# First projections of a decoder layer as seven half-size products in place of eight, in three passes over the tokens

### What does this kernel compute?

```python
def rms_norm(x, g):
    x32 = x.astype(jnp.float32)
    y = x32 * lax.rsqrt(jnp.mean(x32 * x32, axis=-1, keepdims=True) + EPS)
    return (y * g.astype(jnp.float32)).astype(x.dtype)

def conv_layer(x, past, g_pre, w_in, w_conv, w_out, g_post):
    T = x.shape[1]
    h = rms_norm(x, g_pre)
    b_gate, c_gate, u_in, z = jnp.split(h @ w_in, 4, axis=-1)
    u = c_gate * u_in
    up = jnp.concatenate([past.astype(u.dtype), u], axis=1)
    y = b_gate * causal_short_conv(up, w_conv, T)
    out = (y * jax.nn.silu(z)) @ w_out
    return x + rms_norm(out, g_post), up[:, -(CONV_W - 1):]
```

### What was edited?

The 1,024 input features are cut into two halves of 512, the tokens of a pass into two halves of 342 to 344, and the two gates of a pair are the two halves of the output. A pair's product is then a 2x2 by 2x2 block product, which the change forms from seven products (Strassen's scheme in Winograd's order) in place of eight. A unit is one pair of gates for one block of 128 features in one pass over a third of the tokens: 7 steps x 4 x 3 matmuls, 48 units in all. The weights are loaded, summed and split anew in each of the three passes. POOL forms four weight sums of 128x512 in each unit and two of the seven low parts, DVE the other five, ACT the seven high parts. The token sums t1 to t4 are formed once in each pass, for the first one by DVE and POOL at the start, for the two later ones by POOL within the pass before; their 14 splits (seven operands, two halves each) stand in the last unit of the pass before and the first of the new one. Each step's PSUM bank is emptied by DVE (the first by ACT) with an addition to what came before; gating, scaling and taps then work on 684 to 688 columns at a time. The buffers of the output projection are placed anew, and its weights from the third on are split after the last unit.

In the diff, `weight_sum`, the first `weight_lo` and `token_sum` are POOL's; `step` is PE's; `weight_hi` and `snap` are ACT's; the last `weight_lo` and `evacuate` are DVE's. The first loop over units is that of POOL, the second that of DVE.

```diff
-CONV_CHUNK = 412
+HALF = (344, 342, 342)
+START = (0, 688, 1372)
+PASSES = 3
+WIDE = 688
...
+    UNITS = 2 * NF
+    TOTAL = PASSES * UNITS
+    KH = KT // 2
+    STEPS = 7
+    RING = 9
+    HI_AHEAD, LO_AHEAD = 6, 5
+    LAST = 2 * HALF[-1] - NS
+    BLOCK = {0: 0, 2: 2, 5: 3}
+    SUM = {1: 1, 3: 2, 4: 0, 6: 3}
+    MOVES = 6
+    BANKS = 6
+    POOL_LOW = (2, 5)
...
+        def unit(n):
+            return n // UNITS, n % UNITS // 2, n % 2
+        def bank(e):
+            h = HALF[e // STEPS // UNITS]
+            b = e % BANKS
+            return square[:, BANK * (b - 4):BANK * (b - 4) + h] if b >= 4 else x2[b // 2][:, b % 2, 0:h]
...
+        def token_source(p, j, k):
+            h = HALF[p]
+            if j in (1, 5):
+                return t2[:, 2 * k:2 * k + 2, 0:h]
+            if j == 4:
+                return t1[:, 2 * k:2 * k + 2, 0:h]
+            kh, n = {0: (0, 0), 2: (1, 0), 3: (0, 1), 6: (1, 1)}[j]
+            return two(x[:, kh], p, k, n)
+        def weight_source(e):
+            n, j = divmod(e, STEPS)
+            return raw[n % 2][:, BLOCK[j], :] if j in BLOCK else sums[SUM[j]][:]
...
+            def load_w(n):
+                p, i, half = unit(n)
+                if n >= 2:
+                    wait_low(sp, STEPS * (n - 1))
+                    sp.wait_ge(s_wsum, 4 * (n - 1))
+                sp.dma_start(raw[n % 2][:], w_in[i, half]).then_inc(s_raw[n % 2], 16)
...
+            def weight_sum(n, k):
+                one, other = ((raw[n % 2][:, 1, :], raw[n % 2][:, 3, :]), (sums[0][:], raw[n % 2][:, 0, :]),
+                              (raw[n % 2][:, 0, :], raw[n % 2][:, 1, :]), (raw[n % 2][:, 2, :], sums[1][:]))[k]
+                if k == 0:
+                    pool.wait_ge(s_raw[n % 2], 16 * (n // 2 + 1))
+                    pool.wait_ge(s_wsum, 4 * n)
+                if n > 0:
+                    is_low(pool, n - 1, (4, 1, 3, 6)[k])
+                if k in (1, 3):
+                    pool.wait_ge(s_wsum, 4 * n + (1, 2)[k // 2])
+                nc.gpsimd.tensor_tensor(sums[k][:], one, other, ALU.add if k == 0 else ALU.subtract)\
+                  .then_inc(s_wsum, 1)
+            def weight_lo(n, j):
+                e = STEPS * n + j
+                pool.wait_ge(s_whi, e + 1)
+                nc.gpsimd.tensor_tensor(flat(w_lo[e % RING]), weight_source(e), flat(w_hi[e % RING]).bitcast(F32),
+                                        ALU.subtract).then_inc(s_wlo_pool, 1)
...
+            def token_sum3(p, k):
+                for c in (k, 2 + k):
+                    pool.wait_ge(s_scaled, 8 * p + 2 * c + 2)
+                dst = two(x[:, 0], p, k, 1)
+                nc.gpsimd.tensor_tensor(dst, two(x[:, 1], p, k, 1), dst, ALU.subtract).then_inc(s_t3, 1)
+            def token_sum2(p, k):
+                pool.wait_ge(s_t3, 2 * p + k + 1)
+                pool.wait_ge(s_t[5], 2 * p)
+                nc.gpsimd.tensor_tensor(token_source(p, 1, k), two(x[:, 0], p, k, 1), two(x[:, 0], p, k, 0),
+                                        ALU.add).then_inc(s_t2, 1)
...
+            for n in range(TOTAL):
+                p, i, half = unit(n)
+                u = n % UNITS
+                ahead = p + 1 < PASSES
+                if n > 0:
+                    weight_lo(n, 5)
+                if n > 0 and half == 1:
+                    multiply_u(n - 1)
+                if n + 1 < TOTAL:
+                    weight_sum(n + 1, 0)
+                    weight_sum(n + 1, 1)
+                if p > 0 and u == 0:
                     for k in range(2):
+                        token_lo(p, 6, k)
+                if n > 2 and half == 0:
+                    scale_silu(n - 1)
+                if n + 1 < TOTAL:
+                    weight_sum(n + 1, 2)
+                    weight_lo(n + 1, 2)
+                    weight_sum(n + 1, 3)
+                if n == 1:
+                    for k in range(5):
+                        newton(0, k)
+                if n == 2:
+                    scale_silu(1)
+                if ahead and 4 <= u <= 6:
+                    add_squares(p + 1, u - 3)
+                if ahead and u == 7:
+                    fold_squares(p + 1)
+                if ahead and u == 8:
+                    for k in range(2):
+                        token_sum3(p + 1, k)
+                if ahead and u == 9:
+                    for k in range(2):
+                        token_sum2(p + 1, k)
+                if ahead and u == 10:
+                    for k in range(2):
+                        token_sum1(p + 1, k)
+                if ahead and u in (12, 13):
+                    for k in ((0, 1, 2), (3, 4))[u - 12]:
+                        newton(p + 1, k)
+                if ahead and u == UNITS - 1:
+                    for k in range(2):
+                        token_lo(p + 1, 2, k)
+                    for k in range(2):
+                        token_sum4(p + 1, k)
...
+            def step(n, j):
+                p, i, half = unit(n)
+                h = HALF[p]
+                e = STEPS * n + j
+                if n % UNITS == 0:
+                    pe.wait_ge(s_t[j], 2 * (p + 1))
+                is_low(pe, n, j)
+                if e >= BANKS:
+                    m, k = divmod(e - BANKS, STEPS)
+                    if k == 0:
+                        pe.wait_ge(s_s, m + 1)
+                    else:
+                        pe.wait_ge(s_ev, 6 * m + k)
+                out = bank(e)
+                hi, lo = w_hi[e % RING], w_lo[e % RING]
+                for k in range(KH):
+                    th, tl = t_hi[j][:, k, 0:h], t_lo[j][:, k, 0:h]
+                    nc.tensor.matmul(out, hi[:, k, :], th, start=k == 0, stop=False)
+                    nc.tensor.matmul(out, hi[:, k, :], tl, start=False, stop=False)
+                    last = nc.tensor.matmul(out, lo[:, k, :], th, start=False, stop=k == KH - 1)
+                last.then_inc(s_step, 1)
...
+            def weight_hi(e):
+                if e >= STEPS * TOTAL:
+                    return
+                n, j = divmod(e, STEPS)
+                if j in BLOCK:
+                    act.wait_ge(s_raw[n % 2], 16 * (n // 2 + 1))
                 else:
+                    act.wait_ge(s_wsum, 4 * n + SUM[j] + 1)
+                if e >= RING:
+                    act.wait_ge(s_step, e - RING + 1)
+                nc.scalar.activation(flat(w_hi[e % RING]), weight_source(e), ACT.Copy).then_inc(s_whi, 1)
...
+            def snap(n):
+                act.wait_ge(s_step, STEPS * n + 1)
+                if n > 0:
+                    act.wait_ge(s_ev, 6 * n - 4)
+                nc.scalar.activation(s_sb[:, 0:HALF[n // UNITS]], bank(STEPS * n), ACT.Copy).then_inc(s_s, 1)
...
+            def weight_lo(e):
+                if e >= STEPS * TOTAL or e % STEPS in POOL_LOW:
+                    return
+                dve.wait_ge(s_whi, e + 1)
+                nc.vector.tensor_tensor(flat(w_lo[e % RING]), weight_source(e), flat(w_hi[e % RING]).bitcast(F32),
+                                        ALU.subtract).then_inc(s_wlo, 1)
...
+            def evacuate(n, j):
+                h = HALF[n // UNITS]
+                m = n // 2
+                s, q, r, v = s_sb[:, 0:h], q_sb[:, 0:h], r_sb[:, 0:h], v_sb[:, 0:h]
+                out = bank(STEPS * n + j)
+                dve.wait_ge(s_step, STEPS * n + j + 1)
+                if j == 1:
+                    dve.wait_ge(s_s, n + 1)
+                    if n > 0:
+                        dve.wait_ge(s_ev, 6 * n - 2)
+                    nc.vector.tensor_tensor(q, out, s, ALU.add).then_inc(s_ev, 1)
+                if j == 2:
+                    if n % 2 == 0:
+                        dve.wait_ge(s_uc, m)
+                    elif m >= 2:
+                        dve.wait_ge(s_ystore[m % 2], 16 * (m // 2))
+                    nc.vector.tensor_tensor(first_gate(n, 0), out, s, ALU.add).then_inc(s_ev, 1)
+                if j == 3:
+                    dve.wait_ge(s_ev, 6 * n + 1)
+                    nc.vector.tensor_tensor(r, out, q, ALU.add).then_inc(s_ev, 1)
+                if j == 4:
+                    if n % 2 == 0:
+                        dve.wait_ge(s_tap2, m)
+                        dve.wait_ge(s_keep, m)
+                        if n >= UNITS * (PASSES - 1):
+                            dve.wait_ge(s_lastu, m - NF * (PASSES - 1))
+                    else:
+                        dve.wait_ge(s_y, m)
+                    dve.wait_ge(s_ev, 6 * n + 3)
+                    nc.vector.tensor_tensor(second_gate(n, 1), out, r, ALU.add)
+                    nc.vector.tensor_tensor(v, out, q, ALU.add).then_inc(s_ev, 1)
+                if j == 5:
+                    nc.vector.tensor_tensor(second_gate(n, 0), out, r, ALU.add).then_inc(s_ev, 1)
+                if j == 6:
+                    dve.wait_ge(s_ev, 6 * n + 4)
+                    nc.vector.tensor_tensor(first_gate(n, 1), out, v, ALU.add).then_inc(s_ev, 1)
...
+            for n in range(TOTAL):
```

(320 more changed lines are left out.)

684 lines of the change are left out of this document (288 added, 396 removed).

### What did one profiled run look like?

One profiled execution on the slowest core, in us unless ns is written; L12 is line 12 of the kernel. 1 busy time (PEld: TensorE's weight loads), 2 busy tenths in 40 slices (PEclk: granted clock), 3 DMA queues, 4 the chain that ended last, 5 costly groups with the idle time before them and its releaser, 6 DMA issues. The chain is left out here.

```text
span 2659.2 us, 37875 instructions
## 1 busy us (share of the span) xinstructions
PE 2556.5 (96%) x13998; PEld 2336.8 (88%) x13998; DVE 1224.2 (46%) x2519; ACT 856.6 (32%) x2096; POOL 592.4 (22%) x611
## 2 busy tenths in 40 slices
PE   7889999999999969999999999999999999899997
PEld 6789999999987748777899999998888889788885
DVE  6732222222233333211244545343566665688884
ACT  5421111111135533111000000002566566666662
POOL 1011111211112121111122222223222122243433
PEclk9999999999999989999999999999999999999998
DMA  5233232323255645494345454646776655644441
GB/s 205 68 118 112 76 111 86 117 76 108 87 169 166 189 147 158 142 284 145 97 109 123 107 129 100 142 95 191 247 257 210 223 191 184 213 139 160 156 152 66
DMA packets 278345, 389.11 MB, mean 146 GB/s; under 512 B 78536, under 2 KB 201184, under 8 KB 276688
## 3 DMA queue, kind: packets, MB, share of 16 engines
q1 hardware_dynamic: 273072, 343.58, 42.3%
q10 hardware_dynamic: 5152, 44.01, 5.2%
HBM read 267.86 MB, written 163.68 MB: 162 GB/s over the span
## 5 line engine op out<-in xcount | busy, mean ns | idle before, releaser
L301 PE MATMUL a_pair<-a_ht_hi,a_w_hi 128*128 128x412 f32 (+1 forms) x1280 | 453.0, 354 | 34.7 <-POOL a_w_lo L249 20.7
L303 PE MATMUL a_pair<-a_ht_hi,a_w_lo 128*128 128x412 f32 (+1 forms) x1280 | 450.9, 352 | 0.0
L302 PE MATMUL a_pair<-a_ht_lo,a_w_hi 128*128 128x412 f32 (+1 forms) x1280 | 450.8, 352 | 0.0
L1233 PE MATMUL p_pair<-p_ht_hi,p_q_hi 128*128 128x416 f32 (+1 forms) x960 | 336.0, 350 | 0.5 <-DVE p_turned L1367 0.4
L1234 PE MATMUL p_pair<-p_ht_lo,p_q_hi 128*128 128x416 f32 (+1 forms) x960 | 335.7, 350 | 0.0
L1235 PE MATMUL p_pair<-p_ht_hi,p_q_lo 128*128 128x416 f32 (+1 forms) x960 | 334.4, 348 | 0.0
L301 PEld LDWEIGHTS a_pair<-a_ht_hi,a_w_hi 128*128 128x128 f32 x1280 | 243.3, 190 | 43.5 <-issue 24.3
L302 PEld LDWEIGHTS a_pair<-a_ht_lo,a_w_hi 128*128 128x128 f32 x1280 | 243.8, 190 | 1.1
L303 PEld LDWEIGHTS a_pair<-a_ht_hi,a_w_lo 128*128 128x128 f32 x1280 | 243.3, 190 | 0.7
L1426 POOL TENSOR_TENSOR p_q_out<-p_q_out,p_turned 128x416 f32<-128x416 f32 (+1 forms) x120 | 142.3, 1202 | 397.6 <-DVE p_turned L1367 327.3
L1952 PE MATMUL p_pair<-g_w_hi,g_rows_hi 128*128 128x512 f32 (+1 forms) x520 | 220.4, 424 | 4.4 <-DVE g_rows_lo L2405 4.1
(11 more groups left out here) (215 smaller groups left out, 5108.5 us busy)
## 6 DMA issues: line engine op xcount, KB each, us to landing
out_cache_kv_g_sample<-cache_kv_g ACTq DMA_DIRECT2D x72, 410.0 KB, 3.7
p_table<-rope_columns SPq DMA_DIRECT2D x60, 416.0 KB, 3.2
scratch_q_tiles<-p_q_out SPq DMA_DIRECT2D x48, 512.0 KB, 5.7
g_q_raw<-scratch_q_tiles SPq DMA_DIRECT2D x48, 512.0 KB, 4.5
scratch_partial<-g_parts SPq DMA_DIRECT2D x32, 520.0 KB, 5.6
g_parts<-scratch_partial SPq DMA_DIRECT2D x32, 520.0 KB, 5.4
a_w_raw<-a_w_in SPq DMA_DIRECT2D x32, 512.0 KB, 4.4
g_rows_hi<-scratch_ht_tiles SPq DMA_DIRECT2D x29, 512.0 KB, 5.9
```

The lines of the kernel that those rows point to most:

```text
L301: nc.tensor.matmul(out, hi, ht_hi[:, k, cols], start=(k == 0), stop=False)
L302: nc.tensor.matmul(out, hi, ht_lo[:, k, cols], start=False, stop=False)
L303: last = nc.tensor.matmul(out, lo, ht_hi[:, k, cols], start=False, stop=(k == KT - 1))
L1233: nc.tensor.matmul(out, hi, ht_hi[:, k, cols], start=(k == 0), stop=False)
```

### How long did it take before?

| | before |
|---|---|
| median of 3 runs | 2657.29 us (2652.73 to 2660.18) |
| profiled execution, its own time | 2661.31 us |
| its span | 2659.2 us |
| PE busy | 2556.5 us (96%) |
| DVE / ACT / POOL busy | 1224.2 / 856.6 / 592.4 us |
| granted TensorE clock, mean | 0.984 of full speed |

### What was predicted before the run?

PE was taken to bound the stage before the output projection. Terms of 11 + 625 + 48 + 16 + 10 + 6 gave 716 us in place of 772, 56 less, so 2601 us, between 2562 and 2645.

### Did it help?

New time over old: 1.0307, so slower.

The kernel became slower: 2739.43 us (median of 4 runs, 2735.53 to 2742.7) against 2658.73 us before, a ratio of 1.0307 (95% interval 1.0284 to 1.0329). The profiled execution took 2735.53 us with a span of 2733.8 us, 74.6 us over that of before.

What follows compares the result with a forecast made beforehand.

Steps and rivals of the forecast that it cites:

- 4,032 matmuls without waits: Stage before the output projection: matmuls of 342 to 344 columns at 0.155 us each, 625 us in all.
- lost before 100 us: loading, first sums and splits: Start of the stage: 11 us of loading, then 48 us for the first unit's fill and low clock.
- pass boundaries: At each of two boundaries, ten extra token splits on DVE, about 0.85 us each, lose 8 us.
- DVE's hand-overs: Steady state: DVE's work fits only just with its hand-overs, so 10 us are charged for all units.
- weight splits at the end: After the last unit: the last weight splits come there and cost 6 us.
- PE bounds the stage before: Kernel before, away from the start: PE issues 537 matmuls in 100 us without idle time, at full clock.
- a matmul of 342 to 344 columns takes less in proportion: Changed stage: time goes with columns, so 0.186 us for about 411 columns becomes 0.155 us.
- the first unit pays for sums and splits in a row: Start: sums, squares and splits come in a row before its steps; fill and low clock cost 48 us.
- POOL needs 9.0 us and DVE 9.0 us in a unit of 13.0 us: Each unit in steady state: both engines' work, DVE's before waits, fits within the time of 84 matmuls.
- DVE and POOL waiting on each other: Every unit, with waits on ACT too: 13.0 becomes 14.7 us, adding 82 us, about 2673 us; slower 0.07.

### Why was the prediction wrong?

The prediction was 2601 us, faster; measured were 2739.43 us, slower by 3.07%. The main cause: DVE and POOL block each other, and their work in a unit (one pair of gates for one block of 128 features and a third of the tokens, 84 matmuls) doesn't fit one after the other into PE's time for it. DVE's low part of 512 columns, an operation with two inputs in SBUF, takes 0.68 us alone and 1.45 us beside a POOL operation. That made DVE the limit, 96 to nearly 100% busy, at 16.4 us a unit where PE needs 13.3. With POOL's four weight sums and two low parts of each unit cut to 32 columns, and DVE's work left whole, the kernel took 2582.22 us.

The steps one by one, in us until the output projection starts (a floor of 637 for 4,032 matmuls, and 2 for the twelve of the mean squares):

| term | predicted | measured |
|---|---|---|
| 4,032 matmuls without waits | 625 | 637 (0.158 each) |
| lost before 100 us: loading, first sums and splits | 59 | 55 (285 matmuls by then) |
| lost after it: pass boundaries, DVE's hand-overs, weight splits at the end | 16 + 10 + 6 = 32 | 153 |
| stage, to the first matmul of the output projection | 716 | 847 |

The losses are what is left of the time after 0.158 us for each matmul: 100 - 285 x 0.158 = 55, and 747 - 3,759 x 0.158 = 153. In 117 of the 153 us PE stood idle. In the other 36 its matmuls ran further apart than 0.158 us; the mean granted clock there was 0.97, and 0.86 in the two stretches of 50 us around the beginnings of the second and third passes, where PE had waited most. With POOL's columns cut, the loss after 100 us, counted in the same way (595.4 - 3,683 x 0.158), was 13.5 us.

- That PE bounds the stage before, and that a matmul of 342 to 344 columns takes less in proportion: right. 0.186 us for some 411 columns became 0.158, not 0.155, which is 12 us.
- That the first unit pays for sums and splits in a row: right, and near in size. The first matmul came at 16.6 us and not at 11, and 38 more were lost by 100 us where the prediction had 48, so part of the agreement is luck.
- That POOL needs 9.0 us and DVE 9.0 us in a unit of 13.0 us, so that both fit side by side: this is the step that failed. Each of these was a sum of durations measured with the other engine mostly idle; in the kernel before POOL is busy in 16% of the steady stretch and DVE in 23%. The single durations were near (0.68 us for a low part alone against 0.61, 0.50 for an evacuation against 0.48, 1.29 for a POOL sum against 1.22). Side by side a low part took 1.15 to 1.32 us in the mean, a 684-column gating product 2.28 against 0.85, and a POOL sum 1.57. What blocks can be added up, as an estimate from these lengths: five low parts and about three wide products of DVE are 6.0 us, six weight operations and one product of POOL 9.4 us at their lengths when free. One after the other they make 15.4 us, more than PE's 13.3 and near the 16.4 measured. The short copies come on top, 1.26 us beside POOL where 0.16 was enough. So the 10 us charged for DVE in all units, and with it the 16 for the boundaries, where both have still more to do, became most of the 153, which shrank to 13.5 with POOL's columns cut.
- The prediction did name DVE and POOL waiting on each other as the way to end slower, at 14.7 us a unit and 2673 us, with a chance of 7%. It spoke of waits, for each other and for ACT. The fixed order of hand-overs, which would make such waits, is not the cause: with all hand-overs left as they are and only POOL's columns cut, PE issued 1,241 of 1,266 possible matmuls in 200 us. What the prediction lacked is that an operation itself becomes longer beside the other engine, without a wait between them: the profile counts the time as busy.
- POOL as the engine that limits is out too. ACT waits 291 us for POOL's sums, but with only DVE's low parts cut to 32 columns, and POOL as loaded as ever (busy in 93% of 100 to 300 us), the kernel took 2621.32 us. And with POOL's weight work given to DVE, six operations more in each unit for the engine that limits, it took 2678.29 us, 61 us less than with the work shared. There the mean of DVE's low parts fell from 1.18 to 0.86 us.
- The tail: from the last matmul of the stage to the first of the output projection PE waits 9.47 us, where the prediction charged 6 for weight splits. What ends the wait is the split of the first tile of `y`: in DVE's order it stands behind the last unit's evacuations and gating, with 1.84 us of waiting for a product of POOL, and one weight split of 1.22 us.

This bears out a rule of the Trainium skill, in SBUF — State Buffer, "Who interferes with whom": a DVE instruction with two SBUF inputs contends with a GpSimd instruction that reads SBUF, the one that loses blocks in full, and a DVE instruction with at most one SBUF input isn't touched, unless it runs in a mode that takes both ports, which a copy can. The traces agree: 0.68 us against 1.45 for the low part, 0.50 against 0.50 for the evacuation with its operand in PSUM, and 0.17 us against 0.86 for one of 32 columns, which ended 0.06 us after POOL's. The copy of two columns, with one input in SBUF, took 0.16 us alone and 1.26 beside POOL, so one-input operations aren't safe as such.

What stays open: how the 157 us between 2739 and 2582 divide between DVE standing still for POOL and POOL's sums arriving late because they stand still for DVE. Cutting either engine's columns shortens both.

### What carries over to other kernels?

Before giving DVE and POOL each their share of a budget, count the operations of DVE with both inputs in SBUF, and its copies within SBUF, and add POOL's busy time to them: in this case the two sums went one after the other and not side by side. Here 9.4 us of POOL and 6.0 us of DVE don't fit into 13.3 us. A duration read from a trace where the other engine is idle is a lower bound; look in the timeline for the same operation beside the other engine before using it. A scheme that saves PE an eighth of its products pays in sums, splits and evacuations on the other engines: with POOL's weight work cut to 32 columns it was 77 us faster than the kernel before, with the work in place 81 us slower. With that work moved to DVE, and nothing left out, it was still 0.65% slower than the kernel before, so no version here with all of the work in place gained.

### What did the runs show of the hardware that was not expected?

- Blocking goes by the length of the other engine's operation and not by one's own: a copy of two columns (`a_halo_kept`) took DVE 1.26 us in the mean beside POOL against 0.16 alone, a `tensor_scalar` operation of eight columns 1.23 against 0.23, and 32 columns of a low part 0.81 us in the mean.
- It goes both ways. With DVE's stream of SBUF operations denser (POOL's work moved to it), POOL's product of 684 columns took 3.15 us in the mean, against 1.79 before that move; this is put down to DVE's stream and was not tried apart.
- ACT and PE showed nothing of it: ACT's high parts of 512 columns took 0.62 us in the mean, and matmuls went on at 0.158 us when their operands were there.
